# The last attention unit of a streaming encoder layer: its second gate block projected behind the third, fifth and seventh tile

## The chip, the core and the metric

The kernel runs on one core of one Trainium2 chip, as one launch. The metric is the device time of that launch in microseconds (us), as a median of several executions. An execution that the hardware profiler has recorded has a time and a span (first to last instruction) of its own.

## The reference

One inference step of an encoder layer, for 1024 prompt frames and 64 sample frames with a cache of 1024 rows:

```
z  = rms_norm(x) @ w_in            # q/k/v/forget of branch A, q/k/v of branch B, gates A and B
oA = fox_attend(...)               # 8 heads x 64, causal, with a forget bias
oB = diff_attend(...)              # 4 heads, softmax(map 0) - lam * softmax(map 1), chunk mask
ob = rms_norm(oB, subln_b) * (1.0 - LAMBDA_INIT)
m  = sigmoid(gate_a) * (oA @ w_oa) + sigmoid(gate_b) * (ob @ w_ob)
x1 = x + m @ w_out
y  = x1 + w_down( silu(a) * b ),   [a|b] = causal conv3( rms_norm(x1) @ w_up )
```

Beside y the step returns the new keys, values, forget values and the last up-projected rows. The two gates are 1024 columns wide each: 16 blocks of 128 columns in all.

## The kernel before

The engines run five hand-written instruction streams that meet at semaphores: TensorE (PE) multiplies, VectorE (DVE) and ScalarE (ACT) evacuate and convert, GpSimd (POOL) and SyncE (SP) issue the DMAs. Each stream is in order.

**Units.** After a prologue come eight attention units: four of kind A (two heads of branch A each), then four of kind B (one head with its two maps). A unit works on the 1088 frames of one 128-column slice. Units 0 to 6 also project and prepare q, k and v of the next unit. Unit 7, the last, has no next unit; beside its attention it only has its two gate blocks to project, G0 and G1.

**Jobs.** Projecting a block is three jobs, one for each stretch of frames (364, 364 and 360): G00, G01, G02 for the first gate block, G10, G11, G12 for the second. A gate job is 24 matmuls on PE: 8 blocks of the inner dimension by 3 passes (high by high, high by low, low by high halves of the numbers). It goes into one of two PSUM banks (`bank`), and ACT evacuates it with a tanh (line 1244), G0 into `zv`, G1 into `sqq`. The bank alternates with the number of the job, and a job waits until the job two before it is evacuated. CS0 is a short job that finds the scale of the cached values, OT0 to OT2 transpose the unit's output `o_tm` into `o_all`.

**Tiles.** The attention of a unit goes over nine tiles of 128 queries in the order `TILES = [7, 6, 5, 8, 4, 3, 2, 1, 0]`; tile i has i + 1 blocks of keys, tile 8 is the sample with its cache. In the text "the third tile" is the third of this order, tile 5; the fifth is tile 4, the seventh tile 2. For a tile of kind B the chain is: scores on PE into `psS` (S), DVE adds the distance term, stores `sc` and finds the row's extreme (`smin`, line 1876), ACT takes the exponential of both maps (E, line 1392), DVE combines the maps (C, lines 1886 to 1893), PE transposes the result into `psT` (T, lines 970 and 974), ACT and DVE split it into `pT_h` and `pT_l` (lines 1160 and 1605), PE multiplies by the values into `psO` (AV), DVE evacuates (line 1913), ACT squares (line 1411).

**The order** is written out by `unit_plan`, the same list for every engine. `slots` says which jobs stand where: key (n, 0) is behind the transposes of tile number n (counted from 0), the product AV of the tile before and the exponential of the next tile, and ahead of the scores of tile n + 2; key (n, 1) is behind those scores. So PE does at tile n: T of n, AV of n - 1, the jobs of (n, 0), scores of n + 2.

**After the units** the merge begins: for each of 8 output blocks, `o_h`/`o_l` (halves of `o_all`, made by ACT at line 1160 and DVE at line 1600, eight blocks of each) times w_oa and w_ob on PE into `psS` and `psT`, then the gates (`m_a`, line 1974). `o_all` holds the outputs of all eight units. Those of units 0 to 6 lie in DRAM (`o_scr`) and come in one DMA of 3808 KB. Its place in SBUF is that of the normalised input `xn`, which the gate jobs read, so both its issue on POOL and SP's first loads of w_oa and w_ob wait for the last gate job:

```
        wait(sp, "pj_f", J_PRO + 7 * J_UNIT + INDEX["B", False][0]["G12"])
...
        pool.wait_ge(S["pj_f"], J_PRO + 7 * J_UNIT + INDEX["B", False][0]["G12"])
        pool.wait_ge(S["st_o"], 16 * 7)
        pool.dma_start(o_all[:, 0:7, :], o_scr.rearrange("u p t -> p u t")).then_inc(S["ld_o"], 16)
```

In POOL's stream the stores of the two gates of unit 7 (line 705) stand ahead of this load; each waits until ACT has evacuated its G02 or G12. ACT's stream after the unit makes the high halves of the two first weights (`w_h`), waits for the load (`ld_o`) and then makes `o_h` block by block.

Of the kernel before, what the change touches and what calls it, by code (L numbers as in the profile page):

```python
# [71 lines left out]
def unit_plan(kind, nxt):  # L72

    if nxt:
        slots = {"first": [("WA", 2), "Q0"], "second": [("WA", 3), ("WA", 4), "Q1", ("WP", 0)],
# [8 lines left out]
    else:  # L84
        slots = {"first": ["G00"], "second": ["G01"], "third": ["G02"], (0, 0): ["G10"], (1, 0): ["G11"], (1, 1): ["CS0"],
                 (2, 0): ["G12"], "end": ["OT0", "OT1", "OT2"]}
    at_once = {"CS0": [("CB",)]}
    then = {"CS0": [("VC",)], **({"VT2": [("ROOT",)]} if nxt else {})}
    later = {"VS0": [("VB",)], "CS0": [("VCL",)], **({"V2": [("VA",)], "VT2": [("RD",)], "G02": [("SCALE",)]} if nxt else {})}
    for a, b in WEIGHTS_AFTER[nxt].items():  # L90
        then[a] = then.get(a, []) + [("H", b)]
        later[a] = later.get(a, []) + [("L", b)]
    acts, pending = [], []
    plan = [("GS",)]

    def jobs(slot):
        for n in slots.get(slot, []):
            if isinstance(n, tuple):
                plan.append(n)
                continue  # L100
            plan.append(("J", n))
            plan.extend(at_once.get(n, []))
            acts.extend(then.get(n, []))
            pending.extend(later.get(n, []))

    def act_flush():
        plan.extend(acts)
        acts.clear()

    def flush():  # L110
        act_flush()
        plan.extend(pending)
        pending.clear()

    def scores(n, c):
        if n < NT and c < len(KEY_CHUNKS[TILES[n]]):
            plan.append(("S", TILES[n], c))

    maps = 2 if kind == "A" else 1
    scores(0, 0)  # L120
    jobs("first")
    scores(0, 1)
    jobs("second")
    plan.append(("E", TILES[0]))
    act_flush()
    scores(1, 0)
    if kind == "B":
        plan.append(("C", TILES[0]))
    flush()
    jobs("third")  # L130
    scores(1, 1)
    for n, i in enumerate(TILES):
        plan.append(("T", i, 0))
        if n:
            plan.append(("AV", TILES[n - 1], maps - 1))
        split_tail = n + 1 < NT and len(KEY_CHUNKS[TILES[n + 1]]) == 3
        if n + 1 < NT and not split_tail:
            plan.append(("E", TILES[n + 1]))
        if kind == "B" and n > 1:
            plan.append(("SQO", TILES[n - 2]))  # L140
        if kind == "B" and 4 <= n < NT - 1:
            plan.append(("C", TILES[n + 1]))
        if split_tail and kind == "B":
            act_flush()
            scores(n + 1, 2)
            plan.append(("E", TILES[n + 1]))
        flush()
        jobs((n, 0))
        if split_tail and kind == "A":
            scores(n + 1, 2)  # L150
        if kind == "A":
            plan.append(("T", i, 1))
        if split_tail and kind == "A":
            plan.append(("E", TILES[n + 1]))
        if kind == "B" and n < 4:
            plan.append(("C", TILES[n + 1]))
        act_flush()
        scores(n + 2, 0)
        if kind == "A":
            plan.append(("AV", i, 0))  # L160
        flush()
        if nxt and n == 8:
            plan.append(("SPLIT", 0, 1))
        jobs((n, 1))
        scores(n + 2, 1)
        if n == 0:
            plan.append(("CA",))
    plan.append(("AV", TILES[-1], maps - 1))
    flush()
    if kind == "B":  # L170
        plan.append(("SQO", TILES[-2]))
        plan.append(("SQO", TILES[-1]))
    plan.append(("OFIN",))
    if nxt:
        plan.append(("H", "FIRST"))
        plan.append(("L", "FIRST"))
    jobs("end")
    if nxt:
        plan.append(("SPLIT", 2))
    assert not pending and not acts  # L180
    return plan
# [37 lines left out]
def build(nc, ins, outs):  # L219
# [207 lines left out]
    def hold(e, name, value, own):  # L427
# [4 lines left out]
        e.sem_inc(S[own], 1)  # L432

    PLANS = {(k, n): unit_plan(k, n) for k, n in (("A", True), ("B", True), ("B", False))}
    INDEX = {kn: plan_index(p) for kn, p in PLANS.items()}
    JOBS1 = PROLOGUE_JOBS
# [1772 lines left out]
```

## Time and profile before

| | |
|---|---|
| median of 3 runs | 1921.44 us (1918.46, 1921.44, 1921.92) |
| the profiled execution, its own time | 1918.76 us |
| its span | 1916.9 us |
| mean granted TensorE clock | 0.979 of full speed |
| PE busy | 1782.4 us, 93% |
| DVE busy | 1134.8 us, 59% |
| ACT busy | 780.5 us, 41% |
| last attention unit | about 838 to 909 us of the span |
| merge | 912.7 to about 998 us |

Times of the trace are microseconds from the start of the span. A matmul's duration in the trace includes its way through the array; matmuls in a row start closer together than they last (a 364-column one lasts 0.32 us and the next starts 0.15 us later), so lengths of a stretch are read from starts. The granted clock is 1.00 at TensorE's 2.4 GHz and 0.50 at 1.2 GHz.

### The profile page before, as it was taken

How to read it: one execution, taken by the hardware profiler on the slowest of the kernel's cores; microseconds unless marked ns; L12 is line 12 of the kernel's file. 1: busy time of each engine (PE TensorE's matmuls, PEld its weight loads, DVE VectorE, ACT ScalarE, POOL GpSimd, SP SyncE). 2: the span in 40 equal slices, each digit the busy share in tenths (PEclk: the TensorE clock that was granted, in tenths of full speed). 3: DMA queues.
4: the chain of work that ended last, by engine and by line, in shares of the span. 5: the costliest groups of instructions: out<-in, count | busy, mean ns of one | idle time of the engine just before them, and what ended most of it. 6: DMA issues, size and time to landing. Idle time of an engine off the chain costs nothing.

```text
span 1916.9 us, 32874 instructions
## 1 busy us (share of the span) xinstructions
PE 1782.4 (93%) x12029; PEld 1313.2 (69%) x12029; DVE 1134.8 (59%) x2345; ACT 780.5 (41%) x1328; POOL 109.7 (6%) x184
## 2 busy tenths in 40 slices
PE   5989997999999999996999989999999999999997
PEld 3556665666656565554999976668976679766797
DVE  6465655656476767666654478774247762477621
ACT  5546554555556565555321234442013331133311
POOL 3110101000010101000000000000000000000011
PEclk9989998999999999998999999999999999999999
DMA  6250607043322313133433211111111111111121
GB/s 187 91 154 19 187 0 205 1 100 107 77 85 63 98 45 114 28 100 117 130 123 111 80 34 45 54 44 56 44 34 54 44 47 42 45 44 55 41 86 47
DMA packets 152997, 145.45 MB, mean 76 GB/s; under 512 B 7928, under 2 KB 133986, under 8 KB 152912
## 3 DMA queue, kind: packets, MB, share of 16 engines
q1 hardware_dynamic: 134176, 78.29, 15.2%
q0 software_dynamic: 18736, 65.98, 10.6%
q8 instruction: 59, 0.97, 0.2%
q14 instruction: 26, 0.21, 0.0%
HBM read 113.14 MB, written 31.11 MB: 75 GB/s over the span
## 4 chain that ended last, share of the span: by engine, by line
PE 78%; DVE 8%; issue 5%; ACT 5%; DMA 3%; POOL 0%; DVEq 0%; ACTq 0%; SPq 0%; POOLq 0%
PE bank L758 43%; PE psS L758 17%; PE psO L758 11%; PE psT L974 2%; DMA gate<-gate_scr 2%; DMA cum_s<-c_scr 1%; DVE sc L1876 1%; PE psT L758 1%; DVE peak_w L1618 1%; ACT pT_h L1160 1%; PE bank L786 1%; ACT sc L1392 1%; DMA x_tm<-in_x_prompt 1%; DVE m_a L1974 0%; DVE m_b L1974 0%
## 5 line engine op out<-in xcount | busy, mean ns | idle before, releaser
L758 PE MATMUL bank<-xn_hi,w_h 128*128 128x364 f16 (+1 forms) x984 | 316.2, 321 | 8.7 <-ACT v_tm L1160 2.6
L758 PE MATMUL bank<-xn_lo,w_h 128*128 128x364 f16 (+1 forms) x984 | 315.7, 321 | 0.0
L758 PE MATMUL bank<-xn_hi,w_l 128*128 128x364 f16 (+1 forms) x984 | 314.9, 320 | 0.0
L758 PE MATMUL psS<-x_h,wf_l 128*128 128x364 f16 (+1 forms) x528 | 167.7, 318 | 0.0
L758 PE MATMUL psS<-x_h,wf_h 128*128 128x364 f16 (+1 forms) x528 | 167.7, 318 | 0.0
L758 PE MATMUL psS<-x_l,wf_h 128*128 128x364 f16 (+1 forms) x528 | 167.7, 318 | 0.0
L1523 ACT ACTIVATE ct<-u,vecs 128x1090 f32<-128x1090 f32 x44 | 57.1, 1297 | 259.0 <-DVE u L2091 233.4
L758 PEld LDWEIGHTS bank<-xn_hi,w_h 128*128 128x128 f16 x984 | 97.1, 99 | 73.1 <-issue 10.5
L758 PEld LDWEIGHTS bank<-xn_hi,w_l 128*128 128x128 f16 x984 | 97.3, 99 | 56.9 <-issue 1.7
L758 PEld LDWEIGHTS bank<-xn_lo,w_h 128*128 128x128 f16 x984 | 97.2, 99 | 49.5 <-issue 1.1
L1605 DVE SCALAR_TENSOR_TENSOR pT_l<-psT,pT_h 128x1024 f16<-128x1024 f32 (+8 forms) x72 | 54.4, 756 | 122.5 <-ACT pT_h L1160 122.5
L758 PE MATMUL bank<-x_h,wf_h 128*128 128x364 f16 x352 | 112.6, 320 | 7.5 <-DVE x_l L1605 3.8
L758 PE MATMUL bank<-g_h,w_h 128*128 128x364 f32 x352 | 116.9, 332 | 2.6 <-issue 2.6
L1392 ACT ACTIVATE sc<-sc,smin 128x1024 f32<-128x1024 f32 (+5 forms) x144 | 116.6, 815 | 4.3 <-DVE smin L1876 4.0
L758 PE MATMUL bank<-g_h,w_l 128*128 128x364 f32 x352 | 115.5, 328 | 0.0
L758 PE MATMUL bank<-g_l,w_h 128*128 128x364 f32 x352 | 115.4, 328 | 0.0
L758 PE MATMUL bank<-x_l,wf_h 128*128 128x364 f16 x352 | 112.6, 320 | 0.0
L758 PE MATMUL bank<-x_h,wf_l 128*128 128x364 f16 x352 | 112.5, 320 | 0.0
L1160 ACT ACTIVATE w_h<-wraw 128x1024 fp32r<-128x1024 f32 x40 | 41.9, 1051 | 161.5 <-PE psO L758 161.5
L2154 DVE TENSOR_TENSOR x<-bank,x 128x364 f32 (+1 forms) x32 | 16.6, 535 | 112.2 <-PE bank L758 112.2
L2102 DVE SCALAR_TENSOR_TENSOR ct<-u,vecs,ct 128x1090 f32<-128x1090 f32 x44 | 59.6, 1354 | 30.9 <-ACT ct L1523 29.5
L758 PEld LDWEIGHTS psS<-x_h,wf_h 128*128 128x128 f16 x528 | 51.7, 98 | 29.7 <-issue 0.3
(367 smaller groups left out, 4221.2 us busy)
## 6 DMA issues: line engine op xcount, KB each, us to landing
wraw<-in_w_up SPq DMA_DIRECT2D x44, 512.0 KB, 3.9
wraw<-in_w_in SPq DMA_DIRECT2D x41, 512.0 KB, 7.8
gate<-gate_scr POOLq DMA_DIRECT2D x16, 544.0 KB, 4.4
wraw<-in_w_down SPq DMA_DIRECT2D x16, 448.0 KB, 3.7
cum_s<-c_scr POOLq DMA_DIRECT2D x8, 544.0 KB, 7.9
x_scr<-xT POOLq DMA_DIRECT2D x8, 544.0 KB, 7.3
sqq<-rt_scr SPq DMA_DIRECT2D x16, 272.0 KB, 4.3
sqk<-rt_scr SPq DMA_DIRECT2D x16, 272.0 KB, 5.6
```

What stands on the lines that cost most here:

```text
L758: return pe.matmul(out, w, x, start=first, stop=last, **kw)
L786: r = pe.transpose(bank[0:n, P * j:P * j + P], src[:, P * t:P * t + n], ident[:])
L974: r = pe.transpose(out[:, P * kb:P * kb + P], src[:, P * kb:P * kb + P], ident[:])
L1160: return act.activation(out, in_, ACT.Copy, **kw)
L1392: act.activation(sc[x][m][:, 0:n], sc[x][m][:, 0:n], ACT.Exp, bias=smin[:, low:low + 1], scale=-1.0, accum_out=den[x][:, m:m + 1]).then_in ...
L1523: act.activation(ct[h][:], ub[h][:, 2:TU], ACT.Identity, scale=taps[2][:, bass.ds(b, 1)], bias=cbias[:, bass.ds(b, 1)]).then_inc(S["ct_a"], 1)
L1605: return dve.scalar_tensor_tensor(out, in_, scale, high, ALU.mult, ALU.subtract)
L1618: dve.tensor_reduce(out=peak_w[:, home:home + 1], in_=wraw[home].rearrange("p k c -> p (k c)"), axis=AX, op=ALU.max, apply_absolute_value= ...
L1876: dve.tensor_tensor_reduce(out=sc[x][m][:, k0:k0 + n], in0=psS[:, b:b + n], in1=term, scale=1.0, scalar=smin[:, low - 1:low] if c else 3e3 ...
L2102: dve.scalar_tensor_tensor(ct[h][:], ub[h][:, 1:TU - 1], taps[1][:, bass.ds(b, 1)], ct[h][:], ALU.mult, ALU.add).then_inc(S["c1_d"], 1)
L2154: dve.tensor_tensor(out, ring_d[x % 3][:, 0:m], now, ALU.add).then_inc(S["dn_free"], 1)
```

## The change

The three jobs of the second gate block leave the slots behind the first three tiles of the last unit and stand behind the third, the fifth and the seventh. With that CS0 comes ahead of them in the count of jobs: it is the fourth in place of the sixth. The plans of the other units are the same.

```
     else:
-        slots = {"first": ["G00"], "second": ["G01"], "third": ["G02"], (0, 0): ["G10"], (1, 0): ["G11"], (1, 1): ["CS0"],
-                 (2, 0): ["G12"], "end": ["OT0", "OT1", "OT2"]}
+        slots = {"first": ["G00"], "second": ["G01"], "third": ["G02"], (1, 1): ["CS0"], (2, 0): ["G10"],
+                 (4, 0): ["G11"], (6, 0): ["G12"], "end": ["OT0", "OT1", "OT2"]}
```

On ACT the order shows the jobs by their evacuations. This is the place of the first, second and third tile; `pT_h` is the split of a tile's transposes (1024, 896, 768 and 576 columns: first to fourth tile), `sc` its exponentials, `sqq` the evacuation of a job of the second gate block, `peaks` that of CS0.

```order
@@ -520,8 +520,6 @@
 L1160 ACTIVATE pT_h<-psT,small 128x1024
 L1392 ACTIVATE sc,small<-sc,smin 128x896 x2
-L1244 ACTIVATE sqq<-bank,w_scl 128x364
 L1160 ACTIVATE pT_h<-psT,small 128x896
 L1392 ACTIVATE sc,small<-sc,smin 128x768 x2
-L1244 ACTIVATE sqq<-bank,w_scl 128x364
 L1160 ACTIVATE peaks<-bank 128x128
 L1160 ACTIVATE pT_h<-psT,small 128x768
```

G10 and G11 are gone from behind the first two tiles; behind the third tile a job stands as before, now G10 (364 frames) in place of G12 (360).

On PE this is the fifth tile before: the end of the fourth tile's product with the values (`psO`), the scores of the seventh tile (`psS`, 384 keys), the transposes of the sixth (`psT`, four blocks).

```order
L758 MATMUL psO<-v_hl,pT_h 64x256
L758 MATMUL psO<-v_hl,pT_l 64x128
L758 MATMUL psS<-k_h,q_h 128x384 x2
L758 MATMUL psS<-k_l,q_h 128x384 x2
L758 MATMUL psS<-k_h,q_l 128x384 x2
L974 MATMUL psT<-ident,sc 128x128 x4
```

And the same place of the change, from the last three of the 24 matmuls that now stand between `psO` and `psS`.

```order
L758 MATMUL bank<-xn_hi,w_h 128x364
L758 MATMUL bank<-xn_lo,w_h 128x364
L758 MATMUL bank<-xn_hi,w_l 128x364
L758 MATMUL psS<-k_h,q_h 128x384 x2
L758 MATMUL psS<-k_l,q_h 128x384 x2
L758 MATMUL psS<-k_h,q_l 128x384 x2
L974 MATMUL psT<-ident,sc 128x128 x4
```

G11 now delays the scores of the seventh tile and the transposes of the sixth on PE by its 24 matmuls.

On ACT again, the seventh and eighth tile (`pT_h` of 256 columns is the eighth tile's, the exponentials of 256 and of 128 columns are the eighth's and the ninth's).

```order
@@ -543,4 +542,5 @@
 L1392 ACTIVATE sc,small<-sc,smin 128x256 x2
 L1411 ACTIVATE junk,small<-o_tm,scl 128x128
+L1244 ACTIVATE sqq<-bank,w_scl 128x360
 L1160 ACTIVATE pT_h<-psT,small 128x256
 L1392 ACTIVATE sc,small<-sc,smin 128x128 x2
```

G12, and with it all that waits for the last gate job, now comes behind the seventh of nine tiles. The instructions of DVE, POOL and SP stand in the same order as before.

## Rows read from the trace of the kernel before

**Rows 1.** The page: busy time and share of the span of each engine

```profile
PE 1782.4 (93%) x12029; PEld 1313.2 (69%) x12029; DVE 1134.8 (59%) x2345; ACT 780.5 (41%) x1328; POOL 109.7 (6%) x184
```

**Rows 2.** Stretches: length, PE, PEld, DVE, ACT, POOL busy, granted clock, DMA share, GB/s

```profile
854.00:878.00 24.00, 21.56 (x163) 14.50 (x161) 19.50 (x54) 13.06 (x23) 1.15 (x3) 1.00 0.08 31
888.00:890.00 2.00, 1.94 (x20) 1.52 (x20) 1.60 (x6) 1.40 (x4) 0.00 (x0) 1.00 1.01 407
890.00:892.00 2.00, 0.30 (x3) 0.30 (x4) 1.82 (x9) 0.87 (x4) 0.00 (x0) 1.00 0.97 390
892.00:905.00 13.00, 5.90 (x33) 3.83 (x32) 7.64 (x28) 6.89 (x23) 0.00 (x0) 0.50 0.02 7
912.70:919.30 6.60, 6.60 (x19) 5.48 (x20) 6.60 (x6) 5.20 (x6) 0.00 (x0) 0.50 0.72 207
838.00:840.70 2.70, 2.70 (x12) 1.44 (x11) 0.87 (x1) 1.72 (x3) 0.97 (x2) 0.50 0.07 22
```

**Rows 3.** DVE by time, tiles 1 to 3: start, length, [idle before, releaser]

```profile
858.82 1.15 DVE L1893 SCALAR_TENSOR_TENSOR sc<-sc,small 128x896 f32<-128x896 f32 x1
...
868.27 0.69 DVE L1876 CUSTOM_DVE_ANT_0 sc<-psS,cum_s 128x512 f32<-128x512 f32 x1 [1.60 <-PE psS L758]
...
877.80 0.68 DVE L1876 CUSTOM_DVE_ANT_0 sc<-psS,cum_s 128x512 f32<-128x512 f32 x1
```

**Rows 4.** PE in order of time, first to third tile

```profile
860.63 0.39 PE L758 MATMUL psS<-k_h,q_h 64*128 64x256 f32 x2 [0.97 <-DVE smin L1876]
...
863.33 0.32 PE L758 MATMUL bank<-xn_hi,w_h 128*128 128x364 f16 x1
...
867.12 0.50 PE L758 MATMUL psS<-kc_h,q_h 64*128 64x512 f32 x2
...
872.33 0.33 PE L758 MATMUL bank<-xn_hi,w_h 128*128 128x360 f16 x1
...
876.10 0.50 PE L758 MATMUL psS<-k_h,q_h 64*128 64x512 f32 x2
```

**Rows 5.** PE in order of time, fifth to eighth tile

```profile
885.97 0.44 PE L758 MATMUL psS<-k_h,q_h 64*128 64x384 f32 x2
...
887.91 0.66 PE L974 MATMUL psT<-ident,sc 128*128 128x128 f32 x4 [1.15 <-DVE sc L1893]
888.40 0.27 PE L758 MATMUL psO<-v_hl,pT_h 128*128 128x256 f16 x1
...
889.32 0.39 PE L758 MATMUL psS<-k_h,q_h 64*128 64x256 f32 x2
...
891.70 0.61 PE L974 MATMUL psT<-ident,sc 128*128 128x128 f32 x3 [1.76 <-DVE sc L1893]
892.10 0.42 PE L758 MATMUL psO<-v_hl,pT_h 128*128 128x256 f16 x1
...
893.52 0.47 PE L758 MATMUL psS<-k_h,q_h 64*128 64x128 f32 x2
...
895.01 0.69 PE L974 MATMUL psT<-ident,sc 128*128 128x128 f32 x2 [0.59 <-DVE sc L1893]
```

**Rows 6.** POOL in order of time: gate store, load of the outputs, first gate loads

```profile
877.36 0.53 POOL L705 DMA_DIRECT2D gate_scr<-sqq  x1 [21.94 <-ACT sqq L1244]
877.93 0.98 POOL L719 DMA_DIRECT2D o_all<-o_scr  x1
908.62 1.10 POOL L729 DMA_DIRECT2D gate<-gate_scr  x2 [29.71 <-ACT o_all L1160]
```

**Rows 7.** DMA issues, 876 to 896 us: count, KB each, us to landing

```profile
o_all<-o_scr POOLq DMA_DIRECT2D x1, 3808.0 KB, 16.5
```

**Rows 8.** The start of the merge: ACT, DVE and PE in order of time

```profile
909.79 8.10 ACT L1160 ACTIVATE o_h<-o_all 128x1088 fp32r<-128x1088 f32 x8
...
911.27 9.70 DVE L1600 TENSOR_TENSOR o_l<-o_all,o_h 128x1088 fp32r<-128x1088 f32 x8
...
912.70 0.65 PE L758 MATMUL psS<-o_h,w_h 128*128 128x364 f32 x1 [5.40 <-DVE o_l L1600]
```

## Prediction

> **What bounds the kernel now.** I read the page first: PE is busy for 93% of the span [rows 1], so over most of the kernel a job on PE costs its own length. Then the stretches around the last unit. During its first three tiles PE is nearly full, 21.56 us of 24; later it is not: 1.94 us of 2, then 0.30 of 2, then 5.90 of 13 [rows 2]. In that second half a tile waits for a chain over ACT and DVE. Last the engines in order of time, to see which wait ends last at each tile. At the first tile PE stands 0.97 us for DVE's row extreme (`smin`) although a gate job has been done before it; DVE is the late one. At the second tile it is the other way round: DVE stands 1.60 us for PE's scores [rows 3, 4]. From the sixth tile on PE stands ahead of each tile's transposes for DVE's combined probabilities: 1.15, 1.76 and 0.59 us [rows 5]. At the end PE waits 5.40 us for the low half of the unit's outputs before the merge begins [rows 8].
>
> **The change, step by step.** A job occupies PE from its first matmul to the next scores: 867.12 - 863.33 = 3.79 us for 364 frames, 876.10 - 872.33 = 3.77 us for 360, both at the full clock [rows 4].
>
> *First tile: G10 leaves, 0.* Its cover is the chain of exponential and combine. DVE combines from 858.82 for 1.15 us and then takes the scores; PE's next scores wait for those (0.97 us idle) [rows 3, 4]. That chain doesn't see the job. Could the job have held the chain up, the gain would be at most 3.79; the idle row speaks for the other end, 0.
>
> *Second tile: G11 leaves, -1.60.* Without the job the scores are there before DVE has finished the combine, so DVE's 1.60 us of idle time [rows 3] goes. The rest of the 3.79 is DVE's own work. All after it moves by as much.
>
> *Third tile: G10 in place of G12, 0.* The job ends at 876.10 and DVE takes the scores behind it only at 877.80 [rows 3, 4], 1.7 us later, since it waits for the exponential and combines first. It is as long as before within 0.02 us.
>
> *Fifth tile: G11 comes, +2.64.* PE has 1.15 us of idle time there, ahead of the sixth tile's transposes at 887.91; the job takes 3.79, so 3.79 - 1.15 = 2.64. Queued behind the job on PE are the scores of the seventh tile (before at 885.97) and these transposes [rows 5]; ACT waits for the transposes to split them and stands in line for the exponential of the seventh tile, so the chain moves as a whole. If the chain could make use of the delay the cost would be nearer 0, if the idle time could not be used 3.79; the order on PE speaks for 2.64. The sixth tile is then where the chain bounds again, later by 2.64 - 1.60 = 1.04 us.
>
> *Seventh tile: G12 comes, +2.05 at the full clock.* Before, from its transposes to the eighth tile's, 895.01 - 891.70 = 3.31 us, at the half clock (0.50 from 892 on [rows 2]). With the job, at the full clock: transposes 892.10 - 891.70 = 0.40; eight matmuls of the product with the values, of which ten take 889.32 - 888.40 = 0.92, so 0.74; the job 3.77; the scores half of (895.01 - 893.52 - 0.59) = 0.45. Sum 5.36, so +2.05 [rows 4, 5]. At the half clock the job alone costs some 3.8 more (a rival, below).
>
> *Unit's own chain:* -1.60 + 2.64 + 2.05 = +3.1 us at the unit's end.
>
> *The load behind G12.* This is the term that I think decides. POOL stores the second gate and then issues the load of the other units' outputs, at 877.93; it takes 16.5 us [rows 6, 7]. So from the end of G12 (876.10) to the landing it is 1.83 + 16.5 = 18.33 us. Before, it lands at 894.43, while ACT only wants it at 909.79 [rows 8]: 15.4 us of cover. With the change G12 ends at 891.70 + 1.04 + 0.40 + 0.74 + 3.77 = 897.65, 21.55 us later. The load lands at 915.98. ACT would want it at 909.79 + 3.09 = 912.88: the cover is gone and 3.1 us are missing. The first high half then starts 915.98 - 909.79 = 6.19 us later than before. Of this DVE gives 0.4 back: its first `o_l` started at 911.27, 0.38 after the first `o_h` (one eighth of 8.10 plus the pipeline, about 1.1 us) had ended, since DVE was still busy with a weight; now that is long done. PE begins the merge 5.8 us later. SP's loads of w_oa and w_ob have the same start, the end of G12, but are small beside it. The first gate loads on POOL, issued at 908.62 [rows 6], would be issued some 3 us later, behind the big load in the queue, and are wanted only when PE has the first two products of the merge. The merge is a stretch in which PE is full again, so nothing of the 5.8 comes back.
>
> *Sum:* the profiled execution would go from 1918.76 to 1924.6 us. It is 2.7 us faster than the median of the runs shown; from the median it is 1927.2. I take 1926.8, nearer to the median, since two of the three runs lie there: slower. By about 0.2% (3.8 us) the measurement can tell a change from none.
>
> **Rivals.**
>
> *A (forecast): the load bounds the start of the merge, G12 runs at the full clock:* +5.8, 1924 to 1928.5.
>
> *B: G12 runs at the half clock.* Before, the clock fell to 0.50 at 892, behind a stretch in which PE worked 0.30 us of 2 [rows 2], and that is exactly where G12 now begins. For it: the chain leaves the same idle time (1.76 us) ahead of the seventh tile. Against it: G11's 3.8 us of dense work now end only some 3.8 us before it. How long PE works before the clock is given back: over 2.7 us of full work in one place, 6.6 in another [rows 2]. So the price goes from half of 2.7 = 1.4 to the whole job, 3.8, plus 0.8 for the products: +7.2 to +10.4; middle 1930. The Trainium skill, "TensorE: Matmul & The Clock Gate", Part 1, says of the clock that "the default state is throttled, and activity releases the throttle", and that idle stretches between bursts bring it back; by that rule a lone job between idle stretches is a candidate for the half clock, which speaks against a change that puts jobs there. The trace agrees as far as it has such a place, the fall at 892.
>
> *C: the load is hidden after all.* If it needed 13 us in place of 16.5, the merge would follow the unit's chain: +3.1, 1924.5. For it: by the rates of 390 and 407 GB/s [rows 2], 3808 KB alone take about 10 us. Against it: it competes with the same gate store and the same weight loads as before, so the 16.5 should repeat.
>
> *D: not slower.* G12 keeps the clock at 1.00 through the last tiles and the merge starts at full clock. Before, PE works 5.90 us at the half clock from 892 to 905 and 6.60 from 912.7 to 919.3 [rows 2]. At most half of 6.60, 3.3, and some 1.5 of the other would be gained. With the load hidden as in C that is 3.1 - 4.8 = -1.7: no change that can be told. It decides only if the load lands before about 913 and the clock survives the 5.4 us in which PE waits ahead of the merge [rows 8]; that wait speaks against it, since 1.76 us of idle time went before the earlier fall.
>
> *E: the load is slowed by what now falls on top of it.* The first two gate loads (1088 x 128 numbers of 4 bytes each, 544 KB) would be issued while it is under way. At 400 GB/s they take 2.7 us; shared evenly, the load lands that much later: +8.5, 1929.9. The Trainium skill, "DMA: Bandwidth & Descriptors", section "Two DMAs through the same engine are not ordered", says that within one queue of one DMA engine the descriptors start in order; by that the gate loads would stay behind and E would not happen. No row here shows two such loads from POOL on top of each other to test it.
>
> **How the numbers follow.** A 0.50, B 0.20, C 0.12, D 0.08, E 0.10. The time is A's, 1926.8. The range of 8 in 10 takes in A, C and E and most of B: 1922 to 1931; A's own is 1924 to 1929. Slower by over 0.2%: 0.42 of A, all of B and E, a little of C: 0.73. Within 0.2%: the rest of A, most of C, D: 0.24. Faster: 0.03, from D with a luckier start.
>
> **What would show it.** In the profile after: no idle time of DVE ahead of the fourth tile's scores; transposes of the sixth tile right behind scores, without idle; the load issued near 899 to 900 and landing near 916; ACT idle for about 3 us ahead of `o_h`, released by a DMA; PE's first `o_h` matmul near 918.5. I am wrong if ACT doesn't wait there (C), if the clock row of G12 says 0.50 (B), if the first or third tile's interval gets shorter (the job was not hidden), or if PE still idles ahead of the sixth tile's transposes.

## The result, and the profile after

The changed kernel is slower: median 1925.34 us of 20 runs (1922.5 to 1930.4), beside 1919.49 us for the kernel before, run in between. The ratio is 1.0034, 95% interval 1.0028 to 1.0041, which is 6.5 us (5.4 to 7.9); the two medians are 5.85 us apart. One of the 20 executions of the kernel before took 3636.99 us and is left out of the ratio, which compares fast executions alone. The forecast was 5.8 us more, and 1926.8 us as the time.

The profiled execution of the changed kernel took 1922.77 us, its span is 1920.9 us, only 4.0 us more than before. The rest hides ahead of the change: the first transposes of the last unit start at 851.56 us, before at 853.98, though no instruction up to there is another. Executions differ there by some microseconds (851.6 to 856.6 over the ten traces of this study). So times are compared from that point, T1, on. From T1 to the first gating of the merge (DVE `m_a`) it was 68.45 us before and is 74.52 now: 6.07 more. With the 2.42 us of the earlier start added back, the spans differ by 6.4, near the timed difference.

PE in order of time, first to second tile and second to third, which answer to [rows 4]:

```profile
858.21 0.58 PE L758 MATMUL psS<-k_h,q_h 64*128 64x256 f32 x2 [4.52 <-DVE smin L1876]
...
859.15 1.75 PE L974 MATMUL psT<-ident,sc 128*128 128x128 f32 x7
...
866.01 0.50 PE L758 MATMUL psS<-kc_h,q_h 64*128 64x512 f32 x2 [1.69 <-DVE smin L1876]
```

PE's 0.97 us of waiting for the row extreme became 4.52: nothing behind the job came sooner for its going. It is still DVE that is waited for. DVE itself now takes the scores behind the combine of the second tile without idle time (before 1.60 us [rows 3]):

```profile
865.26 0.68 DVE L1876 CUSTOM_DVE_ANT_0 sc<-psS,cum_s 128x512 f32<-128x512 f32 x1
```

Stretches of the changed kernel (length, busy PE, PEld, DVE, ACT, POOL, granted clock, DMA share, GB/s), which answer to [rows 2]:

```profile
855.00:858.00 3.00, 0.00 (x0) 0.00 (x0) 2.17 (x6) 0.85 (x2) 0.00 (x0) 0.59 0.00 0
858.00:862.00 4.00, 3.79 (x22) 3.25 (x23) 3.17 (x12) 1.06 (x2) 0.00 (x0) 0.50 0.00 0
876.00:879.00 3.00, 3.00 (x25) 2.22 (x23) 1.52 (x7) 1.94 (x4) 0.00 (x0) 0.50 0.00 0
890.00:892.00 2.00, 0.36 (x3) 0.37 (x4) 1.82 (x9) 0.80 (x4) 0.00 (x0) 1.00 0.00 0
892.00:898.00 6.00, 5.84 (x48) 3.95 (x46) 2.78 (x13) 3.11 (x10) 0.30 (x1) 1.00 0.05 16
917.00:920.30 3.30, 3.30 (x9) 2.34 (x9) 3.30 (x3) 3.30 (x4) 0.00 (x0) 0.50 0.70 175
```

The clock, before at 1.00 all through the first three tiles, falls to half in the emptied first tile and again at the fourth, behind a wait of PE of 1.43 us (before, 1.49 us stood there and the clock held). Around G12 (892 to 898) it stays at 1.00, although PE was nearly idle just before (0.36 us of 2), and at the start of the merge it is back after 3.3 us, before after 6.6.

The fifth and the seventh tile on PE, which answer to [rows 5]:

```profile
887.12 0.45 PE L758 MATMUL psS<-k_h,q_h 64*128 64x384 f32 x2
...
887.85 0.66 PE L974 MATMUL psT<-ident,sc 128*128 128x128 f32 x4
...
891.63 0.55 PE L974 MATMUL psT<-ident,sc 128*128 128x128 f32 x3 [1.76 <-DVE sc L1893]
...
896.43 0.33 PE L758 MATMUL psS<-k_h,q_h 64*128 64x128 f32 x2
...
896.91 0.44 PE L974 MATMUL psT<-ident,sc 128*128 128x128 f32 x2
```

The transposes behind the two jobs no longer wait for DVE (before 1.15 and 0.59 us), the seventh tile's still do, 1.76 us as before.

POOL, then ACT and PE at the start of the merge, which answer to [rows 6, 8]:

```profile
897.70 0.53 POOL L705 DMA_DIRECT2D gate_scr<-sqq  x1 [44.70 <-ACT sqq L1244]
898.26 0.98 POOL L719 DMA_DIRECT2D o_all<-o_scr  x1
...
914.38 8.12 ACT L1160 ACTIVATE o_h<-o_all 128x1088 fp32r<-128x1088 f32 x8 [3.00 <-DMA o_all<-o_scr]
...
916.96 0.64 PE L758 MATMUL psS<-o_h,w_h 128*128 128x364 f32 x1 [8.19 <-DVE o_l L1600]
```

ACT now waits 3.00 us for the DMA, a wait that wasn't there. The load's own time is what it was (DMA issues of the stretch, which answer to [rows 7]):

```profile
o_all<-o_scr POOLq DMA_DIRECT2D x1, 3808.0 KB, 16.0
```

The ten traces side by side. The first eight columns are from one tile's first transposes to the next tile's; the others are from T1: the issue of the load, ACT's first `o_h`, PE's first matmul of the merge, DVE's first `m_a`. "Wait" is ACT's wait for the load. All are differences of starts in the traces, in us.

| kernel | 1-2 | 2-3 | 3-4 | 4-5 | 5-6 | 6-7 | 7-8 | 8-9 | load | `o_h` | merge | `m_a` | wait |
|---|---|---|---|---|---|---|---|---|---|---|---|---|---|
| before | 7.20 | 8.74 | 9.02 | 4.62 | 4.35 | 3.79 | 3.31 | 2.94 | 23.95 | 55.81 | 58.72 | 68.45 | 0 |
| the change | 7.59 | 7.75 | 9.01 | 4.99 | 6.95 | 3.78 | 5.28 | 2.67 | 46.70 | 62.82 | 65.40 | 74.52 | 3.00 |
| a_only_last | 7.20 | 8.75 | 9.33 | 5.06 | 4.35 | 3.79 | 5.28 | 2.67 | 45.12 | 61.42 | 64.00 | 73.13 | 3.18 |
| b_two_tiles_up | 7.21 | 7.48 | 9.65 | 4.63 | 6.90 | 3.79 | 3.23 | 2.93 | 36.98 | 57.67 | 60.57 | 69.70 | 0 |
| c_first_kept | 7.21 | 7.04 | 10.34 | 5.07 | 7.79 | 3.79 | 6.95 | 2.66 | 49.54 | 66.19 | 68.77 | 77.89 | 3.54 |
| d_one_unit_loaded | 7.59 | 7.75 | 9.02 | 4.93 | 6.94 | 3.79 | 5.28 | 2.67 | 46.64 | 59.66 | 62.56 | 72.15 | 0 |
| e_two_loads | 7.60 | 7.75 | 9.02 | 4.61 | 8.51 | 3.79 | 5.28 | 2.67 | 47.91 | 60.92 | 63.83 | 72.96 | 0 |
| h_extra_first | 7.20 | 7.74 | 9.52 | 4.62 | 8.51 | 3.80 | 5.28 | 2.66 | 48.01 | 64.85 | 67.44 | 76.57 | 3.73 |
| g_behind_cs | 7.21 | 8.14 | 8.86 | 4.62 | 4.36 | 3.79 | 3.23 | 2.94 | 23.35 | 54.98 | 57.89 | 67.01 | 0 |
| k_warm | 7.20 | 8.14 | 8.88 | 4.61 | 4.36 | 3.79 | 3.24 | 2.93 | 23.35 | 54.31 | 57.22 | 66.34 | 0 |

### The profile page after: what moved, and what is told of

Its sections match the earlier page's. It is cut to its first block, busy times and chain, and to the rows that moved or that the text cites. A ratio compares the mean times of both kernels' runs of the same rounds, so it can differ in the third digit from the quotient of the medians.

```text
span 1920.9 us, 32874 instructions
## 1 busy us (share of the span) xinstructions
PE 1779.6 (93%) x12029; PEld 1312.1 (68%) x12029; DVE 1135.2 (59%) x2345; ACT 780.0 (41%) x1328; POOL 109.3 (6%) x184
## 4 chain that ended last, share of the span: by engine, by line
PE 77%; DVE 8%; issue 5%; ACT 5%; DMA 4%; POOL 0%; DVEq 0%; ACTq 0%; SPq 0%; POOLq 0%
PE bank L758 43%; PE psS L758 17%; PE psO L758 11%; PE psT L974 2%; DMA gate<-gate_scr 1%; PE psT L758 1%; DVE sc L1876 1%; DVE peak_w L1618 1%; DMA cum_s<-c_scr 1%; DMA o_all<-o_scr 1%; PE bank L786 1%; ACT pT_h L1160 1%; DMA x_tm<-in_x_prompt 1%; ACT sc L1392 0%; DVE o_l L1600 0%
## 5 line engine op out<-in xcount | busy, mean ns | idle before, releaser
L758 PEld LDWEIGHTS bank<-xn_hi,w_h 128*128 128x128 f16 x984 | 97.0, 99 | 72.1 <-issue 10.9
L2154 DVE TENSOR_TENSOR x<-bank,x 128x364 f32 (+1 forms) x32 | 16.5, 536 | 112.3 <-PE bank L758 112.3
L758 PE MATMUL psO<-v_hl,pT_h 128*128 128x128 f16 (+2 forms) x444 | 66.4, 244 | 7.4 <-DVE o_tm L1913 7.4
```

The source lines that it names most:

```text
L758: return pe.matmul(out, w, x, start=first, stop=last, **kw)
L2154: dve.tensor_tensor(out, ring_d[x % 3][:, 0:m], now, ALU.add).then_inc(S["dn_free"], 1)
```

## Experiments

The theory: half of the loss is the load of the other units' outputs, which is issued behind G12 and has lost its cover; the other half is the time of the two late jobs, less what the second tile gives back. The rivals: that only the matmuls count (load hidden), that the load is slowed by other transfers, and that the clock is the cause. The edits of a_only_last and g_behind_cs are shown against the kernel before, the others against the change; of k_warm only what it adds to g_behind_cs is shown.

### Only G12 moved: a_only_last

```
-(1, 1): ["CS0"], (2, 0): ["G12"], ...
+(1, 1): ["CS0"], (6, 0): ["G12"], ...
```

> The kernel before with G12 alone moved, from behind the third to behind the seventh tile; G10 and G11 stay. Theory of the load: the unit's own chain grows by the seventh tile's 2.0 us, the load is issued some 20 us later and decides the start of the merge, so the time is 4.5 to 5.5 us over the kernel before and ACT waits 3 us for the load ahead of its first high half of the outputs. Rival, the matmuls alone (each job costs what it doesn't find as idle time, the load is hidden): 2 us over. Theory of the clock in the first tiles: since both first jobs stay, the granted clock stays 1.00 from the first to the third tile.

Measured: 1.0034 (1.0022 to 1.0045), 6.5 us over before (4.2 to 8.6); in the trace 4.68 us to the first `m_a`. ACT waits 3.18 us for the DMA. The trace is as the load theory says, the rival's 2 us are out. The timed 6.5 lie above the forecast 4.5 to 5.5, but their interval takes those in. The clock did fall, in the third tile, which I had not forecast: with G12 gone from there PE has nothing to do while ACT and DVE work on the sample's tile, and the third and fourth tile take 0.75 us more in all.

### Each late job two tiles earlier: b_two_tiles_up

```
-(1, 1): ["CS0"], (2, 0): ["G10"], (4, 0): ["G11"], (6, 0): ["G12"]
+(0, 0): ["G10"], (1, 1): ["CS0"], (2, 0): ["G11"], (4, 0): ["G12"]
```

> G10 stays behind the first tile, G11 goes behind the third, G12 behind the fifth. Theory of the load: G12 ends near 888 us, the load lands near 906, ahead of ACT's need at 911, so it costs nothing; what is left is -1.6 (second tile) and +2.6 (fifth tile): 0.5 to 1.5 us over the kernel before, without a wait of ACT for a DMA. Rival, that a gate job anywhere in the second half costs its 3.8 us: 2 us over or more. If the load is late whenever G12 moves at all, 4 us over.

Measured: 1.0010 (1.0001 to 1.0019), 1.9 us over before; in the trace 1.25 us, ACT without a wait:

```profile
910.16 8.11 ACT L1160 ACTIVATE o_h<-o_all 128x1088 fp32r<-128x1088 f32 x8
```

The second and the fifth tile changed by -1.26 and +2.55, near the forecast -1.6 and +2.6. The third took 0.63 us more, its transposes and products at the half clock, which was not forecast, and a clock that came back sooner in the merge gave 0.60 back. The load is issued 13.0 us later than before and costs nothing. Two tiles later still, and it costs 3. It is a matter of cover, not of moving.

### The first job kept: c_first_kept

```
-(1, 1): ["CS0"], (2, 0): ["G10"], (4, 0): ["G11"], (6, 0): ["G12"]
+(0, 0): ["G10"], (1, 1): ["CS0"], (4, 0): ["G11"], (6, 0): ["G12"]
```

> G10 stays behind the first tile, G11 behind the fifth and G12 behind the seventh as in the change. By idle time alone G10 costs nothing behind the first tile and nothing behind the third, so this would run as the change does (6.5 us over the kernel before). Theory of the clock: with the job behind the first tile PE has no 4.5 us of idle time there, the granted clock stays 1.00 up to the second tile's transposes and the first two tiles are 1.4 us shorter in all: 4.5 to 5.5 us over the kernel before. But the third tile now has no job, so the clock can fall there instead and give the same 6.5.

Measured: 1.0045 (1.0033 to 1.0057), 8.6 us over before (6.3 to 10.9), dearer than the change and above both figures of the forecast. The first two tiles took 7.21 and 7.04 us, 1.1 us less than in the change, where 1.4 were expected: with the clock at 1.00 the second tile gives back 8.74 - 7.04 = 1.70, the forecast's 1.60. But the third tile, now empty, took 10.34 us in place of 9.01 and paid more than that. Not all of the 1.33 comes from its emptiness: its transposes had already met a half clock (0.50 from 868 to 870, behind 2.54 us of idle time of PE), as in b_two_tiles_up, where the third tile has a job and took 9.65; in a_only_last it is empty too, met the full clock at its start and took 9.33. Stretches of this kernel there:

```profile
874.00:876.00 2.00, 0.00 (x0) 0.00 (x0) 1.20 (x4) 0.70 (x2) 0.00 (x0) 0.66 0.00 0
876.00:878.00 2.00, 0.74 (x7) 0.74 (x8) 1.82 (x5) 0.00 (x0) 0.00 (x0) 0.50 0.00 0
878.00:881.00 3.00, 3.00 (x23) 2.33 (x21) 1.45 (x5) 1.82 (x4) 0.00 (x0) 0.50 0.00 0
881.00:884.00 3.00, 2.73 (x13) 1.76 (x11) 2.71 (x8) 0.92 (x4) 0.00 (x0) 0.50 0.00 0
```

PE stands still, the clock falls to half, and that holds into the fifth tile, where G11 starts. In this execution both late jobs ran partly at the half clock: the interval with G11 took 7.79 in place of 6.95, that with G12 6.95 in place of 5.28.

### The load cut to a seventh: d_one_unit_loaded

```
-o_all[:, 0:7, :], o_scr.rearrange("u p t -> p u t")
+o_all[:, 0:1, :], o_scr.rearrange("u p t -> p u t")[:, 0:1, :]
```

and ACT and DVE read block 0 for the blocks 0 to 6.

> The change with the load cut to one unit's output (544 KB in place of 3808 KB), which stands in the product for all seven; the other six are left out. Theory of the load: it lands some 10 us earlier, ACT doesn't wait, and the merge starts when the unit's own chain and the two weights allow: 3 us less than the change, 3 to 3.5 us over the kernel before. Rival, that the load is not what sets the start of the merge: the same time as the change, 6.5 over.

Measured: 1.0022 (1.0013 to 1.0031), 4.2 us over before, 2.3 less than the change, where 3 was forecast. The two intervals still touch, so the timed runs alone don't settle it. The trace is the cleanest pair of the study: the tiles are those of the change within 0.06 us, but from the first `w_h` on ACT goes straight on, and the first `m_a` comes at 72.15 in place of 74.52. The load's share is 2.4 us by the gating and 2.8 by the start of the merge; the difference is the clock, which in this execution came back late (9.59 from PE's start to `m_a`, against 9.12).

### The load in two: e_two_loads

```
+pool.dma_start(o_all[:, 0:3, :], o_view[:, 0:3, :]).then_inc(S["ld_o"], 16)
+pool.dma_start(o_all[:, 3:7, :], o_view[:, 3:7, :]).then_inc(S["ld_clog"], 16)
...
+act.wait_ge(S["ld_o" if k < 3 else "ld_clog"], 16 if k < 3 else 32)
```

> The change with the load of the outputs cut in two DMAs, units 0 to 2 and units 3 to 6, each with a semaphore of its own; ACT waits for the second only at its fourth block. Theory of the load: the first part (3/7) lands 4 to 5 us earlier than the whole did, so ACT's 3.0 us of waiting go and the second part is there when it is wanted: 3 us less than the change, 3.5 us over the kernel before, with all the work done. Rival, that both parts share the queue and land together: 6.5 us over, as the change.

Measured: 1.0028 (1.0016 to 1.0040), 5.4 us over before. That alone doesn't stand clear of the change. The trace says why. The two loads, and ACT in order of time:

```profile
o_all<-o_scr POOLq DMA_DIRECT2D x1, 2176.0 KB, 14.6
o_all<-o_scr POOLq DMA_DIRECT2D x1, 1632.0 KB, 9.9
```

```profile
911.65 2.00 ACT L1162 ACTIVATE w_h<-wraw 128x1024 fp32r<-128x1024 f32 x2
913.54 8.11 ACT L1162 ACTIVATE o_h<-o_all 128x1088 fp32r<-128x1088 f32 x8
```

The first part lands 9.9 us after its issue, the second 14.6, and ACT waits for neither: the 3.0 us are gone with all the work done. But in this execution the fifth tile took 8.51 in place of 6.95, because G11 met a half clock:

```profile
883.00:885.00 2.00, 2.00 (x13) 1.34 (x12) 0.91 (x2) 1.99 (x7) 0.00 (x0) 0.50 0.00 0
885.00:887.00 2.00, 2.00 (x10) 1.01 (x10) 1.60 (x5) 0.00 (x0) 0.00 (x0) 0.66 0.00 0
```

The first `m_a` is 1.56 us sooner than in the change. The half clock at G11 took 1.56 and the fourth tile, where the clock held in this execution, gave 0.38 back. Counted from the first `w_h`, which leaves both out, `m_a` comes 2.8 us sooner (13.93 in place of 16.70), the same share as in d_one_unit_loaded. The timed intervals are too wide to show as much.

### Work in the emptied place: h_extra_first

```
+(0, 0): [("EXTRA",)],     # 24 matmuls, the first job of G0 once more
```

> The change with 24 more matmuls behind the first tile, where G10 stood; they repeat the first job of the first gate block into the bank of the next job, which overwrites it, so no result changes. Theory of the clock: PE no longer stands for 4.5 us there, the granted clock stays 1.00, the second tile's transposes take 1.0 us in place of 1.75, and from the first to the third tile's transposes it is 14.3 us as against 15.3 in the change. The whole is 1 us shorter than the change although 3.8 us of work are added: 5.5 us over the kernel before. Rival, that the shortfall at the second tile has another cause (the order of CS0, a bank): 15.3 us again, or more.

Measured: 1.0040 (1.0026 to 1.0053), 7.7 us over before (5.0 to 10.2), where 5.5 was forecast. The first tile took 7.20 in place of 7.59, as it should; but from the first to the third it was 14.94, not 14.3, and the third then took 9.52 in place of 9.01, so no time was won. The forecast of this run was wrong in thinking of one place only. PE of this kernel, ahead of the third tile:

```profile
868.14 0.80 PE L759 MATMUL psS<-kc_h,q_h 64*128 64x512 f32 x2 [2.54 <-DVE smin L1880]
```

```profile
867.00:869.00 2.00, 0.86 (x4) 0.76 (x6) 1.97 (x7) 0.00 (x0) 0.00 (x0) 0.77 0.02 4
869.00:871.00 2.00, 2.00 (x10) 1.35 (x9) 1.70 (x8) 0.00 (x0) 0.00 (x0) 0.50 0.00 0
```

The clock, held in the first tile, fell at the next empty place, where G11 stood before, and again before G11 itself (8.51). The rival that the order of CS0 or a bank costs the time is out: c_first_kept has that same order and gives the full 1.70 back in the execution in which the clock stays.

### Behind CS0: g_behind_cs

```
-(1, 0): ["G11"], (1, 1): ["CS0"], ...
+(1, 1): ["CS0", "G11"], ...
```

> The kernel before with G11 alone moved, from ahead of the fourth tile's first scores to behind them and CS0 (slot of the second tile, behind the scores). DVE then has the scores when its combine ends (its 1.6 us of idle time go), but the next scores come 1.1 us later instead. By the rows: 0.5 us under the kernel before; no difference that can be told. If the job in the new place delays the third tile's transposes by its whole length, 2 us over.

Measured: 0.9988 (0.9979 to 0.9997), 2.3 us under before (0.6 to 4.0). The second tile takes 8.14 in place of 8.74 and the third 8.86 in place of 9.02, 0.76 us where 0.5 was forecast; PE's start of the merge is 0.83 us sooner, the first gating 1.44, of which 0.61 are an earlier return of the clock in this execution. This one is faster than both kernels, by little: the interval just stands clear of none, where the forecast was a difference that can't be told.

### Keeping PE at work before the merge: k_warm

```
+"end": [("WARM", 40), "OT0", "OT1", "OT2"]
...
+for _ in range(48): mm(psS[:, 0:P], ones_b[:], ones_b[:], True, True)   # ahead of merge(0)
```

> The kernel of the run with G11 behind CS0, and beside that 40 small matmuls of a constant (128 columns, bf16, into a bank that the merge overwrites) ahead of the output transposes of the last unit and 48 ahead of the merge, in PE's 4.6 and 5.4 us of idle time. Theory that the half clock at the start of the merge costs time of its own: the clock is 1.00 when PE starts the merge, whose first 6.6 us ran at 0.50; 2 to 4 us under the kernel before, the one version here that is faster. Rival, that the start of the merge is paced by DVE's low halves (1.2 us a block) and the clock is not what counts: 0 to 1 us under.

Measured: 0.9986 (0.9977 to 0.9995), 2.7 us under before. That lies in the first theory's 2 to 4, but g_behind_cs has 2.3 of it without the extra matmuls, and the two are not to be told apart. PE's first matmul of the merge, and stretches ahead of and behind PE's start of the merge (913.9):

```profile
913.86 0.40 PE L758 MATMUL psS<-o_h,w_h 128*128 128x364 f32 x1 [2.62 <-DVE o_l L1605]
```

```profile
907.00:910.00 3.00, 2.65 (x37) 2.19 (x36) 0.00 (x0) 2.57 (x5) 0.22 (x1) 1.00 0.00 0
910.00:913.80 3.80, 1.24 (x23) 1.06 (x20) 3.65 (x4) 3.80 (x5) 0.88 (x2) 1.00 0.71 224
913.80:917.00 3.20, 2.77 (x9) 2.07 (x9) 3.20 (x3) 3.20 (x5) 0.00 (x0) 0.68 1.01 309
```

The clock was at 1.00 when the merge began, and fell right behind; ahead of that start PE had still been idle for 2.62 us. From PE's start to the first `m_a` it is 9.12 us, as in g_behind_cs and in the change, which began at the half clock and had it for some 3.3 us. PE's first four blocks start 1.1 to 1.2 us apart, one for each low half of DVE (9.70 us for eight [rows 8]); DVE's eighth ends at 922.13, and PE's last block of the first products starts at 922.18. What the extra matmuls gave is 0.67 us at the output transposes. The rival was right in the mechanism: DVE paces that start. That holds only up to a point: where the half clock lasted for some 6 us into the merge, as before (9.73) and in d_one_unit_loaded (9.59), the first `m_a` came 0.5 to 0.6 us later.

## Why the prediction was right, step by step

**First tile, forecast 0, measured +0.39.** The job was hidden, as said. What the step left out is what the job did besides: it held the clock. In its place came 4.52 us of idle time and the half clock, at which the scores ahead of the second tile's transposes take longer.

**Second tile, forecast -1.60, measured -0.99.** The idle time of DVE did go, and where the clock holds the tile gives 1.70 back (c_first_kept). In the change the transposes and the product of the second tile run at the half clock and take 0.7 of it.

**Third tile, 0, measured -0.01; fourth, 0, measured +0.37** (the half clock at 876 to 879). No job left the place ahead of this fall, and it is not fixed to the change: with the same order there the clock fell in d_one_unit_loaded (4.93) and held in e_two_loads and h_extra_first (4.61 and 4.62). Why is open.

**Fifth tile, forecast +2.64, measured +2.60. Seventh, +2.05, measured +1.97.** Both as worked out from the length of a job less the idle time.

**Eighth and ninth tile to the first weight, not in the sum, measured -0.42:** the clock that G12 keeps up until 899 shortens the last transposes.

**The unit's own chain:** forecast +3.1, measured +3.9 (from T1 to the first `w_h`). This is the term that was mis-sized, by 0.8 us. The clock took 1.37 (0.39, 0.61 and 0.37 at the first, second and fourth tile) and gave 0.42 back at the end; the fifth and the seventh tile were 0.1 shorter together than forecast. The working priced the clock at the late jobs and the merge only, and put it at nothing in the places that the change empties.

**The load:** forecast 3.1 us of missing cover, measured 3.00 as ACT's wait; issue near 899 to 900, measured 898.26; landing near 916, measured 914.3, with the whole execution 2.4 earlier; counted from T1 the issue came 1.2 us later than forecast and the landing 0.7, since the load took 16.0 and not 16.5. ACT's need came 0.9 later too, so the wait agrees so closely in part because these errors cancel. d_one_unit_loaded and e_two_loads each take the wait away, b_two_tiles_up keeps it hidden by an earlier G12. This is shown. The start of the merge moved by 6.68 us from T1 (forecast 5.8), the first gating by 6.07, since the clock came back 3.3 us sooner. The prediction had said that nothing of the 5.8 would come back in the merge; 0.61 did. That the forecast comes within 0.3 of the 6.07 is partly luck: it left out 0.9 at the start of the merge and 0.6 of the other sign behind it.

**Rivals.** B, the half clock at G12, did not happen in the profiled execution. Of the five other traces with G12 behind the seventh tile it happened in one (c), for 1.67 us, at the low end of the 1.4 to 4.6 that I gave it. G11 behind the fifth tile, for which the prediction had no such rival, met it in three of the four other traces that have it there (c, e and h, not d), for 0.8 to 1.6 us. It is not an alternative to A but a part of the spread of the timed runs. C is out: the load took 16.0 us. D is out: the load was late and the clock didn't last to the merge. Of what it hoped to gain in the merge, 0.61 us did come back; k_warm, whose clock was at 1.00 when the merge began, gained no more there. E is out: the two gate loads were issued at 910.10, while the load was under way, and it took no longer. In the four traces where they overlap the whole load (the change, a, c and h) it took 16.0, 16.2, 16.5 and 16.7 us, in the four where they don't (before, b, g and k) 16.5 to 16.7.

**What stays open:** how often the clock falls at which job. With 2 us of spread in what comes ahead of the last unit, timed runs of six to twelve don't tell it, and a handful of traces don't count it.

## What to carry to other kernels

A hidden job early in a stage can cost nothing where it stands (here G10: without it the first tile was 0.39 us longer), hold the clock, and let the next stage's loads start at its end. Before moving it into later idle time, follow who waits for its end through the DMA queues: here 15.4 us of cover turned into 3.0 us of waiting, while with the last job two tiles earlier the load was still covered. And a hole of 1 or 2 us on an engine takes only that much of a 3.8 us job; the rest goes on the chain.

## What the runs showed of the hardware

- PE's granted clock went from 1.00 to 0.50 around single stretches of idle time of 2.54 us (h_extra_first), 2.62 us (k_warm) and 4.52 us (the change), but did not behind 1.69 and 1.76 us in the change, while before it fell at 892 behind the same 1.76. Behind 1.43 us, at the fourth tile, it fell in the change, and behind 1.49 us in the same place it held before. The same place can go either way: the fifth tile's job took 6.95 or 8.51 us in kernels with one order there (the change and e_two_loads).
- Cutting one load of 3808 KB into 1632 and 2176 KB on one queue brought the first part after 9.9 us where the whole took 16.0, and the second 15.4 us after the first's issue (0.75 + 14.6).
- The Trainium skill, "TensorE: Matmul & The Clock Gate", Part 1, says that idle stretches bring the half clock back; the traces agree, also for a hole that moved work leaves behind (4.52 us of idle time in the change, then 0.50).
